# The first attention layer with feature-major heads, and the tokens' memory as a tenth weight slot

### What does this kernel compute?

```python
c_q, c_kv, k_rope = jnp.split(x @ w_in, [MLA_Q_RANK, MLA_Q_RANK + MLA_KV_RANK], axis=-1)   # 384, 256, 32
q = (rms_norm(c_q, q_norm) @ w_qb).reshape(b, s, h, dq)                                   # dq = 64 + 32
kv = (rms_norm(c_kv, kv_norm) @ w_kvb).reshape(b, s, h, MLA_NOPE + MLA_V)                 # 64 + 64
q = jnp.concatenate([q[..., :MLA_NOPE], rope(q[..., MLA_NOPE:], pos)], axis=-1)
k_r = jnp.broadcast_to(rope(k_rope[:, :, None, :], pos), (b, s, h, MLA_ROPE))
k = jnp.concatenate([kv[..., :MLA_NOPE], k_r], axis=-1)
v = kv[..., MLA_NOPE:]
# causal softmax of q k^T / sqrt(dq) per head, times v, then @ w_o
x = layer_norm(DN_ALPHA * x + y, ln1_g[i], ln1_b[i])
# experts: y += gate[:, e:e + 1] * ((silu(xt @ w1[e]) * (xt @ w3[e])) @ w2[e]); w1, w3, w2 are 2 MB each
```

### What was edited?

The latents are computed feature-major (w_in is the stationary operand), and their transposes are gone. The squares' sums are products with a column of ones. q and k come feature-major too, two heads in one tile of 128 rows; the roots of the norms, now one value per column, are spread over the partitions by a product with ones. The rotary part of q lies in tiles of four heads, its rotation is a product with a constant matrix and two multiplications; the key's rotary part is kept four times. A head's score is two products that add up in one bank: over 64 rows (two heads lie side by side in the row tiles) and over 32 rows (four heads). The values are computed behind the first four heads' scores. Heads go in groups of four, with eight score buffers. Weights of q and kv are laid out anew on the host. The memory of x and xT becomes the experts' tenth slot: it is loaded once xT has been written to memory in HBM and the last gather has read x.

```diff
+QUAD = 4
+MLA_BUFS = 2 * QUAD
+ROPE_PLACE = (0, 2, 1, 3)
...
-EXTRA = 3
+EXTRA = 4
...
+    ang = np.arange(S, dtype=np.float32)[None, :] * freq[p % half][:, None]
+    c[:, C_COS:C_SIN] = np.cos(ang)
+    c[:, C_SIN:C_TURN] = np.sin(ang)
+    f_in, f_out = p[:, None] % ROPE, p[None, :] % ROPE
+    turn = np.where(f_out < half, -1.0 * (f_in == f_out + half), 1.0 * (f_in == f_out - half))
+    c[:, C_TURN:C_SUM] = turn * (p[:, None] // ROPE == p[None, :] // ROPE)
+    c[:, C_SUM:C_SUM_TURN] = f_in == f_out
+    c[:, C_SUM_TURN:C_MLA_END] = turn
...
+    for c in range(CQ + CKV):
+        plan.add(f"latT{c}", c)
+    for nm, b in (("key_parts", 5), ("q_rope0", 6), ("squares", 0), ("q_rope1", 7), ("key_rope", 1), ("q0", 3),
+                  ("roots", 2), ("q1", 4), ("q2", 5), ("q3", 0), ("turned0", 6), ("turned1", 7),
+                  ("k0", 1), ("k1", 3), ("k2", 4), ("k3", 5), ("v0", 4), ("v1", 5), ("v2", 6), ("v3", 7)):
+        plan.add(nm, b)
...
-        plan.add(f"headT{h}", h % 2)
-        plan.add(f"score{h}", 2 + h % 2)
+        plan.add(f"score{h}", h % 4)
         plan.add(f"probT{h}", 4 + h % 2)
     for i in range(H // 2):
         plan.add(f"mla_o{i}", 6 + i % 2)
...
-MLA_SLOTS = {"w_in": (0, "lat3"), "w_qb2": (1, "qkv5"), "w_qb": (2, "qkv5"), "w_kvb": (3, "qkv13"),
+MLA_SLOTS = {"w_in": (0, "key_parts"), "w_qb2": (1, "q3"), "w_qb": (2, "q3"), "w_kvb": (3, "v3"),
              "w_o0": (4, "mla_y3"), "w_o1": (5, "mla_y3")}
 NSA_SLOTS = {"vwg": (3, "vwg1"), "q0": (4, "nq1"), "q1": (5, "nq3"), "c": (0, "vc"), "phi_kw": (1, "kw"), "s": (2, "vs"),
              "w_o0": (3, "nsa_y3"), "w_o1": (4, "nsa_y3")}
-EXPERT_RING = ((0, 1, 2, 3, 6, 7, 4, 5, 8), (5, 0, 1, 2, 6, 7, 3, 4, 8))
+EXPERT_RING = ((0, 1, 2, 3, 6, 7, 4, 5, 8, 9), (5, 0, 1, 2, 6, 7, 3, 4, 8, 9))
+TOKENS_SLOT = 9
...
-        x_t = sb("x_tok", NT * D)
-        xT_t = sb("xT", KD * S)
+        tokens = sb("tokens", NT * D + KD * S)
+        assert NT * D + KD * S == SLOT
+        x_t, xT_t = tokens[:, 0:NT * D], tokens[:, NT * D:]
+        xT_kept = nc.dram_tensor("xT_kept", (P, KD * S), F32, kind="Internal").ap()
...
                             drained(sp, f"{('mla', 'nsa')[l]}_o{i}")
                     if s == normalized and s not in seen:
                         normed(sp, 2 * l, NT - 1)
+                    if s == TOKENS_SLOT and s not in seen:
+                        for q in range(4):
+                            drained(sp, f"{('x1T', 'x3T')[l]}{q}")
+                        sp.dma_start(xT_kept, xT_t).then_inc(xT_saved, 16)
+                        sp.wait_ge(xT_saved, 16 * (l + 1))
+                        filled(sp, f"gather{l}13")
                     seen.add(s)
...
-                for q in range(4):
-                    t, part = divmod(q, 2)
-                    c0, c1 = (0, NB) if part == 0 else (NB, LAT)
-                    ins = pe.matmul(bk(f"lat{q}")[:, 0:c1 - c0], xT[:, k, t * P:(t + 1) * P], w[:, c0:c1],
-                                    start=(k == 0), stop=(k == KD - 1))
+                for c in range(CQ + CKV):
+                    cols = w[:, c:QR:CQ] if c < CQ else w[:, QR + c - CQ:QR + KVR:CKV]
+                    ins = pe.matmul(bk(f"latT{c}")[:, 0:S], cols, xT[:, k, :], start=(k == 0), stop=(k == KD - 1))
                     if k == KD - 1:
-                        fill(ins, f"lat{q}")
-            pe.wait_ge(const_loaded, 32)
-            for q in range(4):
-                drained(pe, f"lat{q}")
-            for c in range(CQ + CKV):
-                nm = f"latT{c // 2}"
-                for t in range(NT):
-                    src = lat3[:, t, c:QR:CQ] if c < CQ else lat3[:, t, QR + c - CQ:QR + KVR:CKV]
-                    ins = pe.transpose(bk(nm)[:, (c % 2) * S + t * P:(c % 2) * S + (t + 1) * P], src, ident)
-                if c % 2 or c == CQ + CKV - 1:
-                    fill(ins, nm)
+                        fill(ins, f"latT{c}")
+                if k % 4 == 3:
+                    for j in range(4):
...
+                        ins = pe.matmul(bk("key_parts")[ROPE * j:ROPE * (j + 1), 0:S], w, xT[:, k - 3 + j, :],
+                                        start=(k == 3), stop=(k == KD - 1))
+                    if k == KD - 1:
+                        fill(ins, "key_parts")
...
+
+            def two_groups(nm, ws, first, c0):
+
+                may_fill(pe, nm)
+                for u in range(2):
+                    for c, w in enumerate(ws):
+                        ins = pe.matmul(bk(nm)[:, u * S:(u + 1) * S], w[:, c0 + u * P:c0 + (u + 1) * P], latT3[:, first + c, :],
+                                        start=(c == 0), stop=(c == len(ws) - 1))
+                fill(ins, nm)
+
+            def queries(j):
+                two_groups(f"q{j}", wq, 0, 2 * j * P)
+
+            def query_ropes(j):
+                two_groups(f"q_rope{j}", wq, 0, H * NOPE + 2 * j * P)
+
             loaded(pe, "mla_w_qb")
             loaded(pe, "mla_w_qb2")
...
-            for step in range(H + 5):
-                h = step
-                if h < H:
-                    if h == H // 2:
-                        for o in (12, 13):
-                            drained(pe, f"qkv{o}")
-                    may_fill(pe, f"headT{h}")
-                    b = bk(f"headT{h}")
-                    for w in range(2):
-                        for t in range(NT):
-                            src = (q4, k4d)[w][:, t, h, :]
-                            ins = pe.transpose(b[0:DQ, w * S + t * P:w * S + (t + 1) * P], src, ident)
-                    fill(ins, f"headT{h}")
-                h = step - 1
-                if 0 <= h < H:
-                    drained(pe, f"headT{h}")
-                    may_fill(pe, f"score{h}")
-                    qk, b = m_qk[h % 3], bk(f"score{h}")
-                    pe.matmul(b[:, 0:P], qk[0:DQ, 0:P], qk[0:DQ, S:S + P], start=True, stop=True)
-                    fill(pe.matmul(b[:, P:3 * P], qk[0:DQ, P:S], qk[0:DQ, S:2 * S], start=True, stop=True), f"score{h}")
...
+                drained(pe, f"latT{c}")
+            query_ropes(0)
+            may_fill(pe, "squares")
+            pe.wait_ge(square_ready, CQ + CKV)
+            pe.wait_ge(ones_set, 1)
+            for t in range(NT):
+                for w, cs in enumerate((range(CQ), range(CQ, CQ + CKV))):
+                    for c in cs:
+                        ins = pe.matmul(bk("squares")[:, 2 * t + w:2 * t + w + 1], square[:, c, t * P:(t + 1) * P], ones[:, 0:1],
+                                        start=(c == cs[0]), stop=(c == cs[-1]))
+            fill(ins, "squares")
+            query_ropes(1)
+            pe.wait_ge(const_loaded, 32)
+            drained(pe, "key_parts")
+            may_fill(pe, "key_rope")
+            pe.matmul(bk("key_rope")[:, 0:S], sum_parts, key_parts, start=True, stop=True)
+            fill(pe.matmul(bk("key_rope")[:, S:2 * S], sum_turned, key_parts, start=True, stop=True), "key_rope")
+            queries(0)
+            may_fill(pe, "roots")
+            pe.wait_ge(roots_spread, 1)
+            fill(pe.matmul(bk("roots")[:, :], ones[:, :], roots_diag, start=True, stop=True), "roots")
+            for j in (1, 2, 3):
+                queries(j)
+            for u in range(2):
+                drained(pe, f"q_rope{u}")
+                may_fill(pe, f"turned{u}")
+                fill(pe.matmul(bk(f"turned{u}")[:, :], turn, q_rope_f[:, 2 * u * S:(2 * u + 2) * S], start=True, stop=True),
+                     f"turned{u}")
+            loaded(pe, "mla_w_kvb")
+            for c in range(CQ, CQ + CKV):
+                drained(pe, f"latT{c}")
+            for j in range(4):
+                two_groups(f"k{j}", [wkv[:, c, 0:H * NOPE] for c in range(CKV)], CQ, 2 * j * P)
+
+            def head_values(o):
+
+                t, half = divmod(o, 2)
+                may_fill(pe, f"v{o}")
+                for c in range(CKV):
+                    c0 = H * NOPE + half * NB
+                    ins = pe.matmul(bk(f"v{o}")[:, :], latT3[:, CQ + c, t * P:(t + 1) * P], wkv[:, c, c0:c0 + NB],
+                                    start=(c == 0), stop=(c == CKV - 1))
+                fill(ins, f"v{o}")
+
+            def quad_scores(u):
+
+                plain_scores(u, (0, 1))
+                rotated_scores(u, range(QUAD))
+
+            def plain_scores(u, pairs):
+
+                for i in [2 * u + x for x in pairs]:
+                        may_fill(pe, f"score{2 * i + x}")
+                    for t, (c0, c1) in enumerate(TILE_COLS):
+                            rows = slice(NOPE * x, NOPE * (x + 1))
+                            pe.matmul(bk(f"score{2 * i + x}")[:, c0:c1], qT[rows, i, t * P:(t + 1) * P], kT[rows, i, 0:c1 - c0],
+                                      start=(t == 0), stop=False, skip_group_check=True)
+
+            def rotated_scores(u, heads):
+
+                for t, (c0, c1) in enumerate(TILE_COLS):
+                    for x in heads:
```

(203 more changed lines are left out.)

226 lines of the change are left out of this document (56 added, 170 removed).

### Where does the old version spend its time?

How to read it: one execution, slowest core, us unless ns; L and a number is a source line. 1 busy time by engine, 2 the same in 40 slices (tenths; PEclk the granted TensorE clock), 3 DMA queues, 4 the chain that set the end, 5 groups by cost and what they waited for, 6 DMA issues and landing times.

```text
span 758.8 us, 8918 instructions
## 1 busy us (share of the span) xinstructions
PE 720.1 (95%) x3314; PEld 361.3 (48%) x3314; DVE 231.0 (30%) x787; ACT 151.2 (20%) x409; POOL 40.0 (5%) x53
## 2 busy tenths in 40 slices
PE   9998999999999997899999999999999999987995
PEld 6447646533333332335888866546533333332331
DVE  0247536422101210204001589546422101210204
ACT  0228602211101110100102088502211101110100
POOL 1200000000000000001400043000000000000000
PEclk9999999999999999999999999999999999999998
DMA  8993055699999999999964330055699999999992
GB/s 326 411 395 114 1 222 224 264 397 428 428 427 428 428 428 430 428 364 379 387 238 184 111 112 2 1 221 234 263 395 428 428 427 428 428 428 427 428 364 85
DMA packets 30907, 237.84 MB, mean 313 GB/s; under 512 B 2416, under 2 KB 4768, under 8 KB 18192
## 3 DMA queue, kind: packets, MB, share of 16 engines
q1 hardware_dynamic: 29568, 232.86, 75.4%
q0 software_dynamic: 1296, 4.40, 1.5%
HBM read 236.20 MB, written 1.05 MB: 313 GB/s over the span
## 4 chain that ended last, share of the span: by engine, by line
PE 74%; DMA 13%; DVE 9%; issue 2%; ACT 1%; SPq 0%; DVEq 0%; ACTq 0%
PE bank L898 36%; DMA weight_slots<-in_moe_w 12%; PE bank L1098 7%; PE bank L798 7%; PE bank L917 6%; PE bank L1040 4%; DVE work L1440 2%; PE bank L1008 2%; DVE work L1860 2%; PE bank L851 2%; PE bank L1116 1%; DMA weight_slots<-in_mla_w_in 1%; PE bank L948 1%; PE bank L1172 1%; PE bank L1083 1%
## 5 line engine op out<-in xcount | busy, mean ns | idle before, releaser
L898 PE MATMUL bank<-weight_slots,work 128*64 128x512 f32 x1056 | 295.2, 597 | 11.0 <-DMA weight_slots<-in_moe_w 9.9
L898 PE MATMUL bank<-work 128*64 128x512 f32 x480 | 169.1, 594 | 4.3 <-DMA weight_slots<-in_moe_w 3.1
L898 PEld LDWEIGHTS bank<-weight_slots,work 128*64 128x64 f32 x1056 | 95.1, 138 | 158.0 <-issue 156.4
L1240 ACT ACTIVATE work<-bank 128x512 f32<-128x512 f32 (+6 forms) x120 | 53.9, 475 | 263.5 <-PE bank L953 154.4
L898 PEld LDWEIGHTS bank<-work 128*64 128x64 f32 x480 | 52.0, 137 | 77.6 <-issue 76.0
L1666 DVE TENSOR_TENSOR work<-work,bank 128x512 f32<-128x512 f32 x16 | 11.0, 687 | 223.4 <-PE bank L898 223.4
L917 PE MATMUL bank<-work 128*128 128x512 f32 x128 | 61.2, 605 | 0.0
L798 PE MATMUL bank<-weight_slots,work 128*128 128x512 f32 x128 | 59.0, 601 | 0.0
L1098 PE MATMUL bank<-xT,weight_slots 128*128 128x256 f32 x256 | 55.7, 379 | 0.0
L1098 PEld LDWEIGHTS bank<-xT,weight_slots 128*128 128x128 f32 x256 | 48.6, 190 | 6.8 <-issue 0.2
L1312 ACT ACTIVATE work<-bank 128x512 f32<-128x512 f32 x16 | 9.6, 597 | 141.0 <-PE bank L898 140.9
(11 more groups left out here) (187 smaller groups left out, 622.5 us busy)
## 6 DMA issues: line engine op xcount, KB each, us to landing
weight_slots<-in_moe_w SPq DMA_DIRECT2D x58, 2048.0 KB, 21.6
work<-in_moe_w SPq DMA_DIRECT2D x30, 2048.0 KB, 22.4
weight_slots<-in_moe_w SPq DMA_DIRECT2D x16, 1024.0 KB, 11.3
weight_slots<-in_nsa_w_in SPq DMA_DIRECT2D x4, 2048.0 KB, 20.3
weight_slots<-in_mla_w_o SPq DMA_DIRECT2D x2, 2048.0 KB, 31.9
weight_slots<-in_nsa_w_o SPq DMA_DIRECT2D x2, 2048.0 KB, 13.4
weight_slots<-in_mla_w_kvb SPq DMA_DIRECT2D x1, 2048.0 KB, 18.9
work<-in_ln POOLq DMA_DIRECT2D x4, 512.0 KB, 11.3
```

Of the source, the lines that this page charges most:

```text
L898: ins = pe.matmul(out[CAP * x:CAP * (x + 1), :], src(x, k), ws[x][:, k, cols], start=(k == 0), stop=(k == chunks - 1))
L1240: return act.activation(out, in_, ACT.Copy)
```

### How fast was the old version?

| what | value |
|---|---|
| median of 3 runs | 761.25 us (759.98 to 765.15) |
| the profiled execution, its span | 760.85 us, 758.8 us |
| TensorE busy | 720.1 us (95%) |
| VectorE, ScalarE, GpSimd busy | 231.0, 151.2, 40.0 us |
| transfers | 237.84 MB, mean 313 GB/s |

### Faster or slower?

The kernel now needs 0.66% less time.

The changed kernel took 756.12 us (median of 8 runs, 754.23 to 761.43), the kernel before 762.32 us beside it (8 runs). The ratio is 0.9934, with a 95% interval of 0.991 to 0.9958: 6 us faster, where 14 were forecast. The profiled run is one of the two longest: 761.29 us, span 759.0, at a mean granted clock of 0.985, where the profiled run of the kernel before had 0.994.

The account below looks back on a forecast made before the run. TensorE was taken to bound attention, and weight transfers the experts behind it. From 761.25 us, -7 for the attention and -7 for the slot over two layers gave 747 us, 8 times in 10 between 739 and 757.

Parts of the forecast that it names:

- within 1%: Whole kernel: time within 1% of the kernel before, chance 0.23; faster by over 1% had 0.70, slower 0.07.
- The attention, forecast -7: First attention, bounded by TensorE: -3 for latent transposes, +4.5 for products and squares, -7 for head transposes, -1.5 for waits.
- Heads: forecast -8.5: Attention heads: 64 head transposes gone, about 7 us; scores counted 0; values behind the first scores hide about 1.5 us.
- the count of 0 for the scores: Head scores: twice the columns streamed, a gain of 3 us if fully side by side, expected eaten by weight loads.
- Between latents and heads: forecast +1.5: Ahead of the heads: 3.1 us of latent transposes go; four 512-column products, 3.5 us, and squares' sums, about 1, come.
- The slot, forecast -7: Experts: tenth slot moves 2 MB, 5 us, into idle transfer time; writing xT takes some back; about 3.5 us per layer.
- The slower outcome named: Row tiles don't overlap, scores cost 12.5 us more, slot gives nothing: about 766 us; no chance of its own given.
- That ScalarE might hold the heads: Heads: ScalarE, busy 28.15 of 38.7 us, loses head copies but gains values and may hold them; no size or chance.
- The forecast that the loads of the next layer's weights would hardly be touched: Loads of the second norm and the next layer: hardly touched by the change, no time counted.

Follow-up runs that it names:

- the two profiles with filled waits: Changed kernel plus six unread products with ones in each of two first-attention waits: 756.55 us; the same plus squares summed with 128 columns of ones: 755.7 us.

### Why was the prediction wrong?

The prediction was 747 us, a gain of 14: 7 from the first attention and 7 from the tenth weight slot. The measured gain is 6.2 us (756.12 against 762.32). The direction was right and the time lies just inside the range given (739 to 757), but the gain is less than half of the forecast one. At 0.7% of the time it falls in the band "within 1%", which had been given a chance of 0.23.

**The main cause of the measured outcome is that the tenth slot gives nearly all of the gain, and the attention nearly nothing.** With the tenth slot alone the kernel took 757.03 us, 5.5 less than before. With the feature-major heads alone it took 761.64 beside 762.55, a ratio of 1.0001 (0.9973 to 1.003): nothing that these runs can tell from zero.

*The attention, forecast -7, measured about 0: this step failed.* About 4.7 of the 7 us are mis-sized or missing terms, which the timelines show with the clock's falls taken out: the new attention gives 2.3 us. (The stages are read from the run of the changed kernel without the write of xT to memory; its one fall costs 1.7 us there. The transposes of the first norm's second tile, a mark behind the attention, start at 125.20 us in it, so at 123.5 without the fall, against 125.76 before.)

- Heads: forecast -8.5 (64 transposes gone, scores even, 1.5 us of waits hidden). From the first head's work to the projection the stage took 38.8 us and takes 37.4, of which 7.1 are now the values'; one projection product more comes behind it, 0.9 us. So 38.8 - (37.4 - 7.1) - 0.9 = 7.6 us are gained. The mechanism was right, and the count of 0 for the scores was nearly right: a head's scores take 0.59 us, not 0.65, so something uses up most of what side-by-side products save. The prediction expected weight loads to do it; no run separates them. The Trainium skill, "TensorEngine Tiling (Array Packing)", section Theoretical Speedup, gives up to 2 times for 64 rows and up to 4 for 32. This trace stays under both: the four heads' products over 64 rows took 1.51 us and those over 32 rows 0.86, where one after the other they would take 2.6 by the 0.65 us of a head before, so 1.7 and 3.0 times.
- Between latents and heads: forecast +1.5 (3 us of latent transposes gone, 3.5 for four 512-column products, 1 for the squares). Measured +4.5 (from 24.38 to 56.62 us before, from 24.98 to 54.67 now and the values' 7.1 us): the squares' 20 instructions hold TensorE for 2.1 us and not 1, and a new wait of 1.3 us stands before the first scores, because all of q and k must now be drained by VectorE before any head can start. Before, the first head's transposes started without a wait. The other 0.6 us of the 3 that were missed is spread over the products.
- The key's rotary columns, which the prediction left out, come as two groups of products of their own ahead of q, 0.6 us each: +0.8 us in this profile (the latents' products ended at 24.38 us before and end at 25.18). The three stages add up to -7.6 + 4.5 + 0.8 = -2.3 us.

*The rest is TensorE's clock, which the prediction didn't consider.* In the profile of before, the attention ran at 1.00 throughout. After, two profiles of the changed kernel and the one of the heads alone show 0.66 from 54 to 64 us and 0.79 from 84 to 92 us, at half speed in parts of them. They put the second tile's transposes at 128.3 to 128.6 us and not 123.5, so 4.8 us or a little more are lost and the attention ends 2.5 us later than before. Two other profiles show a single fall in the attention, from 30 to 34 us, for 1.7 us. Those 4.8 us are the upper end: the three profiles have mean granted clocks of 0.985, 0.985 and 0.983, and 19 runs of the changed kernel have 0.989 on average, ten with the heads alone 0.9874 and 30 of the kernel before 0.9908. That is 0.0018 to 0.0034 of 760 us, 1.4 to 2.6 us more than the kernel before loses, an estimate. It fits the times: at one and the same granted clock, 0.990, three runs with the heads alone took 760.0 to 760.7 us and five of the kernel before 761.8 to 763.0, about 2 us apart, and over all runs this is gone.

What stood ahead of the falls was a row of one-column products, a wait of 1.3 us followed by products over 64 and 32 rows, and a wait of 1.4 us. With the squares as 128-column products and both waits filled, the clock stayed at 1.00 to 100 us and the second tile's transposes began at 124.3 us. The time was 755.7 us beside 757.65, with intervals that overlap, and that run had two falls in the experts, behind waits of 2.7 us for weights, that the changed kernel's profiles don't have. So the falls are seen in the profiles, while what brings them is only likely: the same one-column products stood in three profiles without a fall behind them. The Trainium skill, "TensorE: Matmul & The Clock Gate", Part 1, names two states of the clock, 1.2 and 2.4 GHz, set by how busy TensorE has been recently. The granted clock here agrees with the two states, as windows of 2 us that lie wholly in a fall show 0.50; the three projection products took 2.7 us at the upper level and 4.2 where part of them ran at the lower.

*The slot, forecast -7, measured -5.5 alone by the medians and -5.7 by the stages of the whole change: right mechanism, a term mis-sized.* The forecast was 5 us per layer for 2 MB moved into an idle stretch, less 1.5 for writing xT out. Without that write the layers' experts took 5.8 and 5.4 us less than before, so the offer was a little more than 5. With it they took 3.4 and 2.3 less: the write costs 2.4 and 3.0 us and not 1.5. It is not only its 1 MB. In the first layer it completes 14.1 us after its issue, behind 6 MB of loads in the same queue, and the slot's load has to wait for it until 2.6 us after the last gather. With the slot alone that load waited for 3.2 us, and the stages gained 1.9 and 2.2 us. The kernel without the write took 749.56 us.

*The rivals.* The slower outcome named (766 us, row tiles that don't overlap and a slot that gives nothing) did not come. That ScalarE might hold the heads did not show either: the transposes waited 0.8 us for it in all. The forecast that the loads of the next layer's weights would hardly be touched held: from the transposes behind the first experts to the second attention's q products it took 12.2 us before and takes 12.2.

### What carries over to other kernels?

Work taken off a busy TensorE can be worth less than its own time, here 2 us or nothing in place of 7: count the small products and the waits that replace it, and read the granted clock of the new stage. One-column products, row-tiled products and waits at a stage's start stood ahead of the falls in this kernel. A change of layout moves the point at which the first consumer may begin; count the drain of everything that it needs as a wait, not only the products. And a write that frees memory for a load can be as late as the queue ahead of it, 14.1 us here: look for a place ahead of the large loads, or another queue, before counting what the freed memory gives (neither was tried here).

### What did the runs show of the hardware?

- One-column products are not cheap: 20 instructions took 2.29 us, and with 128 columns 2.39.
- The same attention fell to the lower clock in different places in different runs, from 30 to 34 us behind the squares, or behind the first scores (57 to 64 us) and the last transposes (87 to 91 us), and the place decided 1.7 or 4.8 us.
- In the second layer's attention, whose code the change leaves alone, the clock fell behind a run of 32 instructions with 32 columns each in some profiles and not in others. The changed kernel's window, and the kernel before's:

```profile
424.00:436.00 12.00, 12.00 (x59) 10.69 (x58) 8.14 (x14) 0.63 (x1) 0.00 (x0) 0.72 0.48 175
```

```profile
424.00:436.00 12.00, 12.00 (x72) 10.48 (x71) 8.16 (x15) 0.63 (x1) 0.00 (x0) 1.00 0.50 175
```

That fall is worth 3.4 us (172.4 us from the transposes behind the first experts to those of the second layer's second tile, against 169.0). It was there with the slot alone too, in a window of 0.72, so it is no work of the heads. Falls are part of the kernel before too: its profiled run has one from 698 to 702 us and a mean granted clock of 0.994, and 25 of 30 other runs lie below that, down to 0.988; where it fell in those, no profile shows.

- A fall can also stand behind a wait for weights. Behind the same waits of 2.7 us in the experts the clock fell to 0.50 in the two profiles with filled waits, around 300 and 696 us, and stayed up in the two of the changed kernel.

Kernels within 1% of each other should be compared with many runs, and their profiles stage by stage.
